# Two value projections computed with tokens stationary and 512 weight columns moving, the forget gate moved ahead of them, and the first operations of the kernel in another order

### What does this kernel compute?

```python
SEQ, DEC_SEQ, D_MODEL = 512, 32, 1024        # 512 prompt tokens and 32 sample tokens; the weights are the same for both
SPLITS = (A_QK, A_QK, A_VW, A_RANK, A_VW, B_W, B_W, B_W)      # 256, 256, 512, 16, 512, 512, 512, 512 columns

def project(h, w_in, w_alpha, b_alpha):
    z = h @ w_in
    aq, ak, av, ag, ar, bq, bk, bv = jnp.split(z, offs, axis=-1)
    log_a = jax.nn.log_sigmoid((ag @ w_alpha + b_alpha).astype(jnp.float32)) / A_TAU
    ...
# h is rmsnorm(x, g) = x * rsqrt(mean(x * x) + EPS) * g, one factor for each token
# gla_chunked: o_intra = scores @ v;  u = (k * exp(b_last - b)).T @ v  in chunks of 64 tokens
# attend: p = softmax(q @ k.T * HD ** -0.5 + bias);  o = p @ v
# outputs: y, the GLA states, and the new rows of keys and values (bk, bv)
```

### What was edited?

Each value is now made in four units of two inner tiles by 512 weight columns. The weights are the moving operand; the stationary one is a tile of 128 tokens of zh or zl. Five PSUM banks collect the five token tiles. The last tile has only 32 tokens: their high and low parts lie side by side as 64 stationary columns in z_rest, and the two halves of the result are added by VectorE. The tokens' factors are brought onto the partitions by six one-column matmuls (token_columns), and ScalarE multiplies by them as it copies the rows out. vT, the transposes of the values and their copies are gone; the new rows of the value are stored from bv. The forget gate's product stands after q and k, ahead of both values, which puts its chain on ScalarE and VectorE beside the value units. At the start of the kernel ScalarE has a small copy ahead of the wait for the vectors, and some splits and stages come in another order on ScalarE and VectorE.

```diff
 DOWN_UNITS = len(GROUPS) * KT
-IN_UNITS = 1 + 8 + 1 + 4 + 12
+IN_UNITS = 1 + 4 + 1 + 4 + 16
 MIX = DOWN_UNITS
-ALPHA = MIX + 9
-SIDE = ALPHA + 1
-SIDE_UNITS = [("v", j) for j in range(4)] + [(c, j) for j in range(4) for c in "qk"] + [("r", j) for j in range(4)]
+ALPHA = MIX + 5
+VALUES = ALPHA + 1
+ROW_UNITS = 4
+SIDE = VALUES + ROW_UNITS
+SIDE_UNITS = [("v", j) for j in range(ROW_UNITS)] + [(c, j) for j in range(4) for c in "qk"] + [("r", j) for j in range(4)]
...
     for tt in range(NTT):
-        at[(0, 2 + tt)] = [("AVT", tt)]
-        at[(7, 1 + tt)] = [("V", tt), ("A_SUMS", tt)]
+        at[(7, 3 + tt)] = [("A_SUMS", tt)]
     gla = []
     for t in range(NTT + 1):
         gla += [("KT", t), ("AT", t)] * (t < NTT) + [("O", t - 1)] * (t >= 1) + [("U", t)] * (t < NTT)
 
-    spread(gla, 3 * KT + 3, 7 * KT)
+    spread(gla, ROW_UNITS * KT + 2, 7 * KT + 5)
...
             return px[(n % 4) // 2][:, n % 2, :]
+
+        value_banks = {"a": [px[1][:, 0, :], px[1][:, 1, :], px[0][:, 0, :], px[0][:, 1, :], pu[0][:, 0, :]],
+                       "b": [pu[0][:, 1, :], pu[1][:, 0, :], pu[1][:, 1, :], px[1][:, 0, :], px[1][:, 1, :]]}
 
         def pair(s, side=None):
             return (side or pu)[s][:, :, 0:HALF]
...
@@ -640,8 +649,9 @@
                     pool.memset(bt[0:CH, 2 * j:2 * j + 2, BAND - CH:BAND], NEG * HD ** 0.5)\
                         .then_inc(*pool_ready.of(("bias", j)))
 
-                pool.wait_ge(evacuated, U + (SIDE + 6))
-                pool.dma_start(new_vT[layer].rearrange("(j p) t -> p j t", p=P), vT[:, :, :]).then_inc(outs, 16)
+                wait_for(pool, rows_added, layer, "b")
+                pool.dma_start(new_v[layer, 0:SEQ, :].rearrange("(t p) d -> p t d", p=P), bv[:, 0:NTT - 1, :]).then_inc(outs, 16)
+                pool.dma_start(new_v[layer, SEQ:T, :], bv[0:DEC, NTT - 1, :]).then_inc(outs, 16)
 
                 def inverse_rms(g, heads, d):
 
...
 
+            def token_columns(layer):
+
+                pe.wait_ge(S_ready, 3 * layer + 2)
+                out = px[1][:, 1, :]
+                for tt in range(NTT - 1):
+                    pe.matmul(out[:, tt:tt + 1], S[:, tt * P:(tt + 1) * P], ident[:, 0:1], start=True, stop=True)
+                pe.matmul(out[0:2 * DEC, NTT - 1:NTT], S[:, T - 2 * DEC:T], ident[:, 0:1], start=True, stop=True)
+                pe.matmul(out[0:DEC, NTT:NTT + 1], S[:, SEQ:T], ident[:, 0:1], start=True, stop=True).then_inc(token_out, 1)
+
+            def row_products(layer, v, U):
+
+                def bank_left(n):
+                    if v == "a":
+                        if n == 1:
+                            pe.wait_ge(token_made, layer + 1)
+                        elif n == 2:
+                            pe.wait_ge(evacuated, layer * UNITS + (ALPHA + 3))
+                    elif n >= 3:
+                        wait_for(pe, rows_kept, layer, ("a", n - 3))
+
+                banks = value_banks[v]
+                for k in range(KT):
+                    w_hi, w_lo = (w[(U + k // 2) % 2][:, k % 2 * 512:(k % 2 + 1) * 512] for w in (unit_hi, unit_lo))
+                    opens, ends = k == 0, k == KT - 1
+                    if k % 2 == 0:
+                        pe.wait_ge(lo_ready, U + k // 2 + 3)
+                    for tt in range(NTT - 1):
+                        if opens:
+                            bank_left(tt)
+                        for n, (z, w) in enumerate(((zh, w_hi), (zl, w_hi), (zh, w_lo))):
+                            mm = pe.matmul(banks[tt], z[:, k, tt * P:(tt + 1) * P], w, start=(opens and n == 0),
+                                           stop=(ends and n == 2))
+                        if ends:
+                            mm.then_inc(*rows_out.of((v, tt)))
+                    if opens:
+                        bank_left(NTT - 1)
+                        pe.wait_ge(rest_made, 2 * layer + 2)
+                    for n, w in enumerate((w_hi, w_lo)):
+                        mm = pe.matmul(banks[NTT - 1][0:2 * DEC, :], z_rest[:, k, :], w, start=(opens and n == 0),
+                                       stop=(ends and n == 1))
+                    if k % 2:
+                        mm.then_inc(unit_done, 1)
+
             def use(layer, u):
 
                 n = use_no[u]
+                if n < 2:
+                    wait_for(pe, rows_kept, layer, ("a", n + 2))
+                elif n == 2:
+                    wait_for(pe, rows_kept, layer, ("b", 3))
+                elif n == 3:
+                    wait_for(pe, rows_added, layer, "b")
                 if n >= 4:
                     wait_left(pe, layer, uses[n - 4])
...
@@ -863,9 +922,10 @@
 
                 norm = 3 * layer + 1
                 first_units(layer * UNITS + MIX, norm)
-                for i in range(0, 4):
-                    for j in range(1 if i == 0 else 0, 2):
-                        products(layer * UNITS + 2 * i + (MIX + 1 + j), (1 + j) % 2, KT, zh, zl)
+                products(layer * UNITS + MIX + 2, 0, KT, zh, zl)
+                token_columns(layer)
+                for n in range(3, 5):
+                    products(layer * UNITS + MIX + n, n % 2, KT, zh, zl)
 
                 pe.wait_ge(lo_ready, layer * UNITS + (ALPHA + 3))
                 pe.wait_ge(evacuated, layer * UNITS + (ALPHA + 1))
@@ -877,12 +937,15 @@
                                            z[:, a * HALF:(a + 1) * HALF], start=(n == 0), stop=(n == 2))
                 mm.then_inc(unit_done, 1)
 
-                def forget_gate_left():
-                    pe.wait_ge(evacuated, layer * UNITS + (ALPHA + 3))
+                row_products(layer, "a", layer * UNITS + VALUES)
+                row_products(layer, "b", layer * UNITS + SIDE)
...
-                    elif kind == "AVT" or kind == "V":
-                        if n == 0:
-
-                            pe.wait_ge(evacuated, layer * UNITS + (ALPHA + 3 if kind == "AVT" else SIDE + 6))
-                        t0, rows = TT[n]
-                        transposes(layer, (kind, n), [vT[:, j, t0:t0 + rows] for j in range(4)], P, rows)
                     elif kind == "KT":
                         if n == 0:
                             wait_for(pe, dve_gate, layer, "kend")
@@ -1045,11 +1102,16 @@
                             item_scores(2 * n + 1)
 
 
-                for b in range(len(SIDE_UNITS)):
+                for b in range(ROW_UNITS, len(SIDE_UNITS)):
                     def before_k(k):
                         for kind, n in steps_of(b, k):
                             step(kind, n)
 
+                    if b == ROW_UNITS:
+                        wait_for(pe, rows_added, layer, "a")
+                        wait_for(pe, rows_kept, layer, ("b", 0))
+                    elif b == ROW_UNITS + 1:
+                        wait_for(pe, rows_kept, layer, ("b", 2))
                     last = b == len(SIDE_UNITS) - 1
                     products(layer * UNITS + (SIDE + b), b % 2, KT, zh, zl, before_k,
                              order=MERGE if last else None, freed="side" if last else None)
...
+            act.wait_ge(const_made, 3)
+            act.activation(sil[:, 0:1], eps[:, :], ACT.Copy)
             act.wait_ge(vec_loaded, 16)
...
             plain_hi(0)
+            first_split(0)
             plain_hi(4)
-            first_split(0)
             plain_hi(1)
             plain_hi(5)
             first_split(1)
@@ -1348,9 +1412,9 @@
             t_split(0, 0)
             b_split(0, 1)
             t_split(0, 1)
+            stage(0, 2, gain)
             first_split(3)
             x_split(2)
-            stage(0, 2, gain)
             first_square(0)
             first_square(1)
             stage(0, 3, gain)
...
-                for i in range(0, 3):
-                    for j in range(2):
-                        split_hi(U + 2 * i + (MIX + 3 + j), (1 + j) % 2, KT * P)
+                split_hi(U + MIX + 3, 1, KT * P)
+                split_hi(U + MIX + 4, 0, KT * P)
+                act.wait_ge(token_out, layer + 1)
+                act.activation(token[:, :], px[1][:, 1, 0:NTT + 1], ACT.Copy).then_inc(token_made, 1)
+                act.wait_ge(z_ready, (layer + 1) * KT)
+                for n, z in enumerate((zh, zl)):
+                    act.activation(z_rest[:, :, n * DEC:(n + 1) * DEC], z[:, :, SEQ:T].bitcast(f32), ACT.Copy)\
+                        .then_inc(rest_made, 1)
                 split_hi(U + ALPHA, 1, 2 * P)
-                split_hi(U + ALPHA + 1, 0, KT * P)
-                split_hi(U + ALPHA + 2, 1, KT * P)
+                split_hi(U + VALUES, 0, KT * P)
+                split_hi(U + VALUES + 1, 1, KT * P)
 
                 act.wait_ge(evacuated, U + ALPHA + 3)
                 act.activation(tmp[:, :, :], la[:, :, :], ACT.Abs).then_inc(*act_gate.of("abs"))
                 wait_for(act, act_gate, layer, "abs")
                 act.activation(tmp[:, :, :], tmp[:, :, :], ACT.Exp, scale=-1.0).then_inc(*act_gate.of("exp_abs"))
```

(108 more changed lines are left out.)

### What does the profiler show before the change?

The page is one execution under the profiler, slowest core; times in us unless marked ns, Lnnn a source line. Parts: engine busy times, 40 slices in busy tenths (PEclk is TensorE's granted clock), DMA queues, the critical chain, the costliest instruction groups (busy, mean ns, idle before and its releaser), DMA issues.

```text
span 2073.4 us, 39109 instructions
## 1 busy us (share of the span) xinstructions
PE 2044.0 (99%) x16368; PEld 1986.5 (96%) x16368; DVE 1366.6 (66%) x2009; ACT 1002.5 (48%) x1596; POOL 133.4 (6%) x166
## 2 busy tenths in 40 slices
PE   8999999999999999999999999999999999999997
PEld 8999999999789999999999999999987899999997
DVE  6777577445557867668786775863555587685764
ACT  7545255332665635435563543542346565352553
POOL 1000000001110000000000000000020100000000
PEclk9999999999999999999999999999999999999999
DMA  6656463222214556646454653522231336464542
GB/s 184 161 141 166 137 163 103 95 73 83 98 64 133 141 168 164 169 124 158 115 151 125 168 158 112 156 91 85 82 129 61 90 117 163 133 157 128 154 112 74
DMA packets 98607, 263.58 MB, mean 127 GB/s; under 512 B 16224, under 2 KB 16304, under 8 KB 98432
## 3 DMA queue, kind: packets, MB, share of 16 engines
q1 hardware_dynamic: 74592, 200.16, 29.2%
q0 software_dynamic: 23840, 60.92, 15.2%
HBM read 253.74 MB, written 11.44 MB: 128 GB/s over the span
## 4 chain that ended last, share of the span: by engine, by line
PE 94%; ACT 2%; DVE 2%; DMA 1%; issue 1%; SPq 0%; DVEq 0%; ACTq 0%
PE pu L685 30%; PE px L807 21%; PE pu L807 21%; PE px L685 14%; PE px L951 2%; PE px L987 1%; PE px L962 1%; PE px L762 1%; PE px L714 1%; PE px L922 0%; DMA raw<-in_down 0%; PE pu L723 0%; PE px L856 0%; PE px L893 0%; PE px L932 0%
## 5 line engine op out<-in xcount | busy, mean ns | idle before, releaser
L1107 ACT ACTIVATE wh<-raw 128x1024 fp32r<-128x1024 f32 (+2 forms) x114 | 115.9, 1016 | 338.9 <-PE pu L685 222.3
L685 PE MATMUL pu<-zh,wh 128*128 128x272 f32 x1024 | 224.5, 300 | 2.5 <-DVE wl L1552 1.6
L685 PE MATMUL pu<-zl,wh 128*128 128x272 f32 x1024 | 211.5, 288 | 0.0
L685 PE MATMUL pu<-zh,wl 128*128 128x272 f32 x1024 | 211.4, 288 | 0.0
L1552 DVE TENSOR_TENSOR wl<-raw,wh 128x1024 fp32r<-128x1024 f32 (+1 forms) x138 | 160.7, 1164 | 50.1 <-ACT wh L1107 40.7
L685 PEld LDWEIGHTS pu<-zh,wh 128*128 128x128 f32 x1024 | 158.7, 188 | 23.4 <-issue 16.9
L685 PEld LDWEIGHTS pu<-zl,wh 128*128 128x128 f32 x1024 | 160.9, 188 | 0.0
L685 PEld LDWEIGHTS pu<-zh,wl 128*128 128x128 f32 x1024 | 160.2, 189 | 0.0
L594 POOL DMA_DIRECT2D raw_y<-in_gate_up x86 | 75.1, 873 | 1302.1 <-DMA raw_y<-in_gate_up 1302.1
L1582 DVE TENSOR_TENSOR wl<-raw,wh 128x1024 fp32r<-128x1024 f32 x86 | 105.2, 1223 | 59.9 <-ACT wh L1144 59.1
L1144 ACT ACTIVATE wh<-raw 128x1024 fp32r<-128x1024 f32 x86 | 91.2, 1060 | 109.6 <-PE px L807 37.9
(11 more groups left out here) (331 smaller groups left out, 6454.6 us busy)
## 6 DMA issues: line engine op xcount, KB each, us to landing
raw<-in_gate_up SPq DMA_DIRECT2D x88, 512.0 KB, 4.1
raw_y<-in_gate_up SPq DMA_DIRECT2D x88, 512.0 KB, 3.9
raw_y<-in_gate_up POOLq DMA_DIRECT2D x86, 512.0 KB, 5.6
raw<-in_down SPq DMA_DIRECT2D x64, 512.0 KB, 3.7
raw<-in_w_in SPq DMA_DIRECT2D x50, 512.0 KB, 3.5
raw_q<-in_gate_up SPq DMA_DIRECT2D x86, 256.0 KB, 4.0
raw<-in_down SPq DMA_DIRECT2D x32, 384.0 KB, 3.8
raw<-in_w_out SPq DMA_DIRECT2D x16, 512.0 KB, 3.6
```

Source lines behind the costliest of these rows:

```text
L685: mm = pe.matmul(out[:, a, 0:HALF], w[slot][:, k * P:(k + 1) * P], z[:, k, a * HALF:(a + 1) * HALF], start=(first and n == 0), stop=(last ...
L1107: act.activation(unit_hi[slot][0:rows, 0:columns], raw_of(("unit", U))[0:rows, 0:columns], ACT.Copy)\
```

### How long did it take before?

| | before |
|---|---|
| time, median of 3 runs | 2073.03 us (2072.15 to 2075.34) |
| time of the profiled execution | 2075.14 us |
| its span in the trace | 2073.4 us |
| TensorE (PE) busy | 2044.0 us, 99%, 16368 matmuls |
| VectorE (DVE) busy | 1366.6 us, 66% |
| ScalarE (ACT) busy | 1002.5 us, 48% |
| GpSimd (POOL) busy | 133.4 us, 6% |
| granted TensorE clock, mean | 0.996 of full speed |

### Did it help?

The edit hardly moved the run time (+0.22%).

The changed kernel takes 2077.37 us (median of 17 runs) against 2072.58 us for the kernel before on the same chips: 1.0022 times as long, with a 95% interval from 1.0015 to 1.003, or 4.8 us more. A gain of 7 us had been forecast. One of the 17 runs of the changed kernel took 3988 us; the ratio leaves it out, and without it the median is 2077.32 us.

The account below looks back on a forecast made before the run. TensorE was taken to bound the kernel; transposes -9.0, products +1.2, token columns +1.2 and start -0.8 sum to -7.4 us. With 0.4 us for new bank waits the forecast was 2066 us, range 2060 to 2075 us.

Parts of the forecast that it names:

- the exchange of the projections: Value projections in both layers: removed transposes give 9.0 us back, products of 512 columns cost 1.2 us more.
- TensorE bounds the kernel: Whole kernel: TensorE is 94% of the chain that ended last, so the change is worth its effect on TensorE's stream.
- The removed transposes: Both values, ten groups of four in each layer: 0.45 us a group, 20 groups give 9.0 us back.
- The step that failed: Value products: 224 matmuls of 512 columns at about 0.217 us, 48.6 us a layer against 48.0, 1.2 us more in all.
- The ground for that view: Kernel's first microseconds: starts 0.225 us apart are 272 columns at 1.2 GHz, so a longer stream mostly hides the 0.012 us.
- The token columns: Six added one-column matmuls and the wait for their result: about 0.6 us in each layer, 1.2 us in all.
- The new wait: Waits after the change: no large new one expected; 0.4 us allowed for new waits on banks.
- the forget gate's chain: Forget gate, behind the long products: its chain gets more room, so no large new wait is expected.
- The start: First matmul's wait for VectorE's low weights: with the split ahead of the 0.75 us copy, 0.8 us comes off.
- The rival of the forecast: Value products: price wholly by columns, 0.236 us, 9.6 us more, 3 us bank waits, 2077 us; slower by over 0.2%: 0.11.

### Why was the prediction wrong?

The forecast was 2066 us (2060 to 2075); the kernel took 2077.4 us, 1.0022 times the kernel before. The main cause of the slowdown is a new wait: in each layer TensorE stands 1.9 us at the attention's first transposes, because GpSimd's load of the biases, which starts only when the linear attention's outputs are stored, now comes too late. The change had moved the last steps of the linear attention five inner tiles later; their last store is issued, in the first layer, 124.9 us after the first matmul of the mixer instead of 118.9, while the scores that need the biases come at 128.6 instead of 128.5. With the last of these steps put back into its old slot, and nothing else changed, the wait was gone and the kernel took 2074.5 us, which cannot be told from the kernel before (1.0008, from 0.9998 to 1.0017). What was to outweigh any such wait, the exchange of the projections, is worth nothing: a mixer without the wait and at full clock took 222.3 us against 221.6 before, and 0.5 of these 0.7 us belong to the steps of the linear attention, which then stand closer together.

Point by point:

- That TensorE bounds the kernel was right: 94% of the chain before and after.
- The removed transposes, 0.45 us for each group of four and 4.5 us in a layer, were sized rightly: in the first layer the matmuls that went took some 52.7 us with the transposes (the kernel before against the one with the step put back), and 48.1 of them are the 384 matmuls of the products, which leaves 4.6 us.
- The step that failed is the price of a matmul of 512 columns. The forecast took 0.217 us, on the view that the 0.012 us by which 272 columns exceed their time at 2.4 GHz would be hidden by a longer stream. Measured are 0.2306 us. The 224 matmuls of a layer take 51.6 us against 48.1 us for the 384 of before, 3.5 us more and not 0.6. Over both layers this is 6 us of the 11 by which the forecast missed. With each matmul made as two of 256 columns the price was 0.119 us, so three sizes lie within 0.001 us of one line, 0.006 us and 0.000438 us a column. By this line about two thirds of what 512 columns take over their time at 2.4 GHz grows with the columns and is not hidden, and a change that passes 10% more columns in fewer matmuls has little to win.
- The ground for that view was that starts of 272 columns lie 0.225 us apart at half clock, with no such excess. It did not hold: rows at half clock did not tell what the excess is at full clock.
- The token columns (the six one-column matmuls that bring the tokens' factors onto the partitions) were priced as six transposes, 0.6 us a layer. Each appears as two records, and they take 1.23 us: 1.3 us more over both layers.
- The new wait was not seen: the forecast said that no large one was to be expected, and allowed 0.4 us. It looked at the forget gate's chain, and not at the load behind the linear attention, whose trigger the change itself moved 6.0 us later. The wait costs 3.8 us over both layers; taking it away gave 2.9 us.
- The start was forecast at 0.8 us. With the start alone the kernel took 0.9992 times the time of before (0.9983 to 1.0001), and the changed mixers with the old start 1.0022 times, as much as with the new one. It is worth 1 us or nothing.
- The rival of the forecast, a price wholly by columns with 3 us of waits, 2077 us, named the right time, and a price that is nearer: 0.2306 lies closer to its 0.236 than to 0.217. That the time came out is in part luck. Its waits were to stand at the change of banks, where the first inner tile of a layer's values took under 0.2 us more than the later ones; the wait for the biases stood in their place.

The sum with the measured terms, against the kernel before: transposes -9.0, products +7.0, token columns +2.5, wait +3.8, start 0 to -1, in all +3.3 to +4.3 us; measured were 4.8, with an interval from 3.1 to 6.2. What is left over lies within that interval and was not followed.

The Trainium skill, on the page "TensorE: Matmul & The Clock Gate" in the section "Back-to-back issue gap", gives N/2.4 + 2.5 ns as the gap of a single matmul at full clock, 216 ns for 512 columns, and 131 ns as the spacing measured in a stream of loads and matmuls. By the formula, an estimate, a layer's products would take 48.4 us. This case's traces agree with neither figure: starts stood 230.6 ns apart for 512 columns, and 125.2 for 272, where the formula gives 116. The measurement decides; why it stands above was not tried.

Half clock (a granted clock of 0.50, 1.2 GHz) was considered as the cause and is not it. Stretches of 3.4 us at half clock, some 1.7 us of loss each, stand in both mixers of the changed kernel's trace and in neither mixer of the trace before; but with the old mixers and the new start one stood there too, and over the timed runs the mean granted clock was 0.9971 after the change (16 runs) and 0.9966 before it (25 runs).

### What carries over to other kernels?

Price a matmul of a new size by a line through two sizes in the traces at the same clock, and not by the hope that a longer stream hides what a shorter one shows; count the columns that pass, padding tiles included, because a matmul for the 32 sample tokens cost as much as one for 128 tokens. When a change moves the step that triggers a load, follow that load to its use: here the trigger came 6.0 us later in the mixer while the use stayed where it was, and a wait of 1.9 us in each layer was the price.

### What did the runs show of the hardware that was not expected?

- Matmuls of fp32r with a stationary tile of their own stood 0.119, 0.125 and 0.2306 us apart for 256, 272 and 512 columns at full clock (of the 256, two in a row shared a stationary tile). The stationary tile's width made little difference for 512 columns: 0.233 us with 64 stationary columns, 0.230 us with 128.
- A one-column fp32 matmul cost 0.22 us against a stationary tile of 128 columns, 0.21 us against one of 64 and 0.15 us against one of 32, in two records each.
- The granted clock fell to half for 3.4 us in mixers of old and new kernels alike, soon after pauses of TensorE of 0.8 to 2.9 us, but not after each of them. In every trace of a kernel that still had the wait for the biases (five of five) it did so after that wait in the first layer, and in none of the three traces without the wait did it do so at that place. With the matmuls of 512 columns made as two, or a tenth of them left out, the mean clock of the timed runs was 0.9940 and 0.9950 instead of 0.9971; why was not tried, and stays open.
